# Forming the low part of a weight block on GpSimd in four pieces of 256 columns

## The diff under test

The subtraction that makes the low part is issued as four instructions of 256 columns each in place of one of 1024. Only the last of the four signals that the split is done. Nothing else is altered.

```diff
+PIECE = 256
...
                 pool.wait_ge(high_done, 2 * n)
-                pool.tensor_tensor(low, ring[:, r, :], high.bitcast(F32), ALU.subtract).then_inc(split_done, 1)
+                for k in range(0, BLK * P, PIECE):
+                    last = pool.tensor_tensor(low[:, k:k + PIECE], ring[:, r, k:k + PIECE], high[:, k:k + PIECE].bitcast(F32),
+                                              ALU.subtract)
+                last.then_inc(split_done, 1)
```

## What the kernel has to compute

```python
# first block
proj = n @ w_in                                   # gated recurrence and windowed attention
merged = sigmoid(gate_r) * (o @ w_br_rec) + sigmoid(gate_a) * (att @ w_br_att)
h = h + merged @ w_out
q = n @ w_q;  k, v = split(mem_n @ w_kv)          # cross-attention to 256 memory rows
h = h + softmax(q k^T) v @ w_o
u, g = split(n @ w_up)                            # 2 x 2816 columns
h = h + (silu(conv3(g)) * u) @ w_down
# second block: two more attentions, the same kind of gated merge, and a last norm
```

## The kernel as it stood

| | before |
|---|---|
| time, median of 3 runs | 1493.73 us |
| time of the profiled execution | 1493.52 us |
| its span in the trace | 1491.4 us |
| TensorE matmul busy | 1452.0 us (97%) |
| VectorE busy | 940.5 us (63%) |
| GpSimd busy | 832.5 us (56%) |
| L572, low part, 221 in the group | 542.1 us, 2453 ns each |
| L570, high part, 221 in the group | 235.6 us, 1066 ns each |
| L569, one column, 223 in the group | 56.9 us, 255 ns each, median 194 ns |
| TensorE busy of 360 us, from 670 to 1030 us (up and down projections) | 358.44 us |

### Profiler output for the unedited kernel

The page is one execution under the profiler, slowest core; times in us unless marked ns, Lnnn a source line. Parts: engine busy times, 40 slices in busy tenths (PEclk is TensorE's granted clock), DMA queues, the critical chain, the costliest instruction groups (busy, mean ns, idle before and its releaser), DMA issues.

```text
span 1491.4 us, 19991 instructions
## 1 busy us (share of the span) xinstructions
PE 1452.0 (97%) x6986; PEld 1147.7 (77%) x6986; DVE 940.5 (63%) x1877; ACT 452.1 (30%) x888; POOL 832.5 (56%) x675
## 2 busy tenths in 40 slices
PE   6999999999999999999999999999999999999998
PEld 5877777766788788777888888887867777667887
DVE  4667797687138423577767774234877897686146
ACT  3555342366123111321100101112343335364112
POOL 4534323443566767466777777776665434444663
PEclk9999999999999999999999999999999999999999
DMA  6221111211333333233323333334225531322331
GB/s 223 60 68 43 43 43 44 71 57 57 113 91 93 112 112 94 76 91 95 98 89 97 100 99 99 102 111 136 85 85 146 107 88 57 113 71 100 111 94 64
DMA packets 37018, 135.61 MB, mean 91 GB/s; under 512 B 4296, under 2 KB 4552, under 8 KB 36296
## 3 DMA queue, kind: packets, MB, share of 16 engines
q1 hardware_dynamic: 33264, 121.13, 26.4%
q10 hardware_dynamic: 3672, 13.35, 3.4%
HBM read 127.64 MB, written 6.82 MB: 90 GB/s over the span
## 4 chain that ended last, share of the span: by engine, by line
PE 84%; DVE 8%; issue 3%; ACT 2%; PEld 1%; POOL 1%; DMA 0%; PEldq 0%; ACTq 0%; SPq 0%; DVEq 0%; POOLq 0%
PE pair L618 24%; PE pair L620 23%; PE pair L619 23%; PE pair L907 3%; PE pair L935 3%; DVE X L1907 2%; PE pair L919 2%; PE pair L835 1%; DVE lev L1916 1%; DVE dx L2063 1%; POOL wL L572 0%; DMA hT<-xT 0%; ACT E L1369 0%; PE pair L822 0%; DVE selm L2337 0%
## 5 line engine op out<-in xcount | busy, mean ns | idle before, releaser
L572 POOL TENSOR_TENSOR wL<-ring,wH 128x1024 fp32r<-128x1024 f32 x221 | 542.1, 2453 | 18.4
L618 PE MATMUL pair<-nH,wH 128*128 128x512 f32 x1048 | 420.3, 401 | 6.3 <-DVE nL L1739 3.3
L620 PE MATMUL pair<-nH,wL 128*128 128x512 f32 x1048 | 409.5, 391 | 0.0
L619 PE MATMUL pair<-nL,wH 128*128 128x512 f32 x1048 | 409.4, 391 | 0.0
L569 POOL TENSOR_TENSOR tick<-tick 128x1 f32<-128x1 f32 x223 | 56.9, 255 | 622.2 <-PE pair L620 612.5
L618 PEld LDWEIGHTS pair<-nH,wH 128*128 128x128 f32 x1048 | 197.3, 188 | 67.2 <-issue 20.4
L570 POOL TENSOR_SCALAR wH<-ring 128x1024 fp32r<-128x1024 f32 x221 | 235.6, 1066 | 0.0
L620 PEld LDWEIGHTS pair<-nH,wL 128*128 128x128 f32 x1048 | 197.3, 188 | 42.0
L619 PEld LDWEIGHTS pair<-nL,wH 128*128 128x128 f32 x1048 | 197.5, 188 | 40.5 <-issue 1.7
L1585 ACT ACTIVATE sgb<-cv 128x512 f32<-128x512 f32 x22 | 13.9, 633 | 209.6 <-DVE cv L2246 209.6
L618 PE MATMUL pair<-aH,wH 128*128 128x512 f32 x176 | 69.1, 393 | 0.0
(11 more groups left out here) (410 smaller groups left out, 2676.7 us busy)
## 6 DMA issues: line engine op xcount, KB each, us to landing
ring<-stream SPq DMA_DIRECT2D x223, 512.0 KB, 3.5
gvec<-gv ACTq DMA_DIRECT2D x1, 2560.0 KB
hT<-xT SPq DMA_DIRECT2D x4, 512.0 KB, 5.9
x_d<-hT ACTq DMA_DIRECT2D x1, 2048.0 KB, 7.3
toep<-gvec ACTq DMA_DIRECT2D x8, 256.0 KB, 3.5
hT<-x_d ACTq DMA_DIRECT2D x1, 2048.0 KB, 7.8
out<-yo SPq DMA_DIRECT2D x4, 512.0 KB, 3.6
cD<-const_d ACTq DMA_DIRECT2D x1, 1345.0 KB, 5.9
```

The costliest lines, as they stand in the source:

```text
L572: pool.tensor_tensor(low, ring[:, r, :], high.bitcast(F32), ALU.subtract).then_inc(split_done, 1)
L618: mm(out, a[0], b[0], start=first, stop=False)
L619: mm(out, a[0], b[1], start=False, stop=False)
L620: return mm(out, a[1], b[0], start=False, stop=last)
```

## A guess before measuring

The prediction took TensorE, busy 97% of the span, to bound the kernel. Up projection 7 us, memory stage 2 us, less about 2 us at stage borders, summed to +7 us: 1501 us, range 1491 to 1511.

## On the chip

Change in run time: +0.93%.

With four pieces the kernel takes 1506.7 us, the median of 4 runs (1506.08 to 1509.97), against 1494.31 us for the kernel before (4 runs, 1491.07 to 1495.04). The ratio is 1.0093, with a 95% interval from 1.0077 to 1.0109: 12.4 us slower. The profiled execution took 1509.97 us, the slowest of the four, so its trace shows 16.8 us more span than the trace of before, about 4 us more than the medians do.

What follows compares the result with a forecast made beforehand.

Steps and rivals of the forecast that it cites:

- VectorE gets in between the pieces: Throughout the split: with four pieces VectorE should get in between them; in the up projection L2245, L2246 and L2249 stand ready.
- Four pieces cost 0.4 us more by themselves: GpSimd's low part: a piece costs 0.61 us plus 0.1 us for its start, 2.85 us for four, 0.4 more.
- Each step let in costs GpSimd some 0.55 us: Up projection: each of L2245, L2246 and L2249, if let in, costs GpSimd some 0.55 us.
- the time at which TensorE wants the split: Up projection: TensorE wants the low part at about 766.5, when the next block is released; it would end near 766.9.
- the stall of 0.3 us a gate block: Up projection: TensorE stalls about 0.3 us in each of 22 gate blocks.
- the term of 7 us: Up projection: stalls of about 0.3 us in 22 gate blocks add 7 us.
- 2 us in the memory stage: Memory stage, splits following without a pause: the 0.4 us shows perhaps five times, 2 us more.
- Shorter VectorE waits at stage borders give back 2 us: Stage borders: VectorE waits get shorter and give back about 2 us.
- VectorE gets in only once or twice, and the slack holds it: Strongest way to no loss: once or twice per split, slack of 1.7 us holds it, only shorter border waits count: 1493 us.

## Review

### Why the prediction had the mechanism and missed the size

The main cause of the 12.4 us (1494.31 to 1506.7 us): in the up projection VectorE's three convolution steps, which stand ready in a row while GpSimd forms the low part, each get in between two pieces. So the split of a gate block ends 1.77 us later than with one instruction (4.22 us for the low part against 2.45), only 1.3 us of that is spare, and TensorE loses about 0.55 us at the start of the next block, 20 times in the up projection. That is 11 us; the trace shows 11.7 us more between the first and the last gate result. With VectorE kept out of the gaps, and all four pieces left in place, the kernel took 1496.47 us; with four pieces in the up projection alone it took 1506.33 us.

The forecast was 7 us more: 7 in the up projection, 2 in the memory stage, and 2 given back at stage borders. The direction and the mechanism came out; the largest term did not.

- **"VectorE gets in between the pieces": right.** The three steps went from 2.76, 0.75 and 0.69 us to 1.10, 1.11 and 1.12. The Trainium skill (SBUF — State Buffer, Who interferes with whom) says that a VectorE instruction with two SBUF inputs contends with a GpSimd instruction that reads SBUF, and that the port pair they share is an exclusive lock. The trace agrees: with two pieces of 512 a step waits for the rest of a piece each time (1.66 and 1.67 us), with four of 256 for the rest of a shorter one (1.10).
- **"Four pieces cost 0.4 us more by themselves": right.** With VectorE held back they take 2.87 us, against 2.45 for the one instruction in the same place: 0.42 us, or 0.14 for each further instruction. I had estimated 0.1.
- **"Each step let in costs GpSimd some 0.55 us": a little high.** It was (4.22 - 2.87)/3 = 0.45 us.
- **The step that failed is the time at which TensorE wants the split, and with it the stall of 0.3 us a gate block and the term of 7 us.** I took the release of the next block, about 766.5 us in the trace of before, as that time. But the release follows the end of the old block's last matmul (766.43), while the new block's first matmul already starts at 766.27, 0.23 us after the start of that last one:

```profile
766.04 0.39 PE L620 MATMUL pair<-nH,wL 128*128 128x512 f32 x1
766.27 0.39 PE L618 MATMUL pair<-nH,wH 128*128 128x512 f32 x1
```

It also needs the signal 0.14 us earlier: in the memory stage of the trace of before, a low part that ends at 492.48 + 2.39 = 494.87 lets a matmul start at 495.01 (GpSimd, then TensorE):

```profile
492.48 2.39 POOL L572 TENSOR_TENSOR wL<-ring,wH 128x1024 fp32r<-128x1024 f32 x1
```

```profile
495.01 0.36 PE L618 MATMUL pair<-mnH,wH 128*128 128x256 f32 x1 [1.11 <-POOL wL L572]
```

The low part of that block ended at 764.82, so the spare time was 766.27 - 0.14 - 764.82 = 1.3 us, not 1.7. A stalled TensorE also loses 0.08 us as it starts again (0.31 us to its second matmul against 0.227). 1.77 - 1.31 + 0.08 is 0.54 us, nearly twice the forecast. My estimates for the pieces, high together, hid a part of that: the low part was forecast at 4.5 us.
- **"2 us in the memory stage": right in size, in part by luck.** The stretch that holds it grew by 1.9 us. I had expected 0.4 us about five times. TensorE's waits for GpSimd grew from 1.4 us in 2 to 6.2 us in 7, and other waits shrank against that. The longest, 2.45 us, stands behind a split whose pieces took 3.73 us, because VectorE got in there too.
- **"Shorter VectorE waits at stage borders give back 2 us": right in size, in one place.** The fourth attention, where TensorE had waited 2.3 us for VectorE's row maxima (L2063), became 3.1 us shorter, and with four pieces in the up projection alone it did not.
- **Not forecast: 3.1 us in the down projection.** There TensorE waits for GpSimd seven times, 2.1 us in all, where it did not wait before. It is the same mechanism with other steps: VectorE's low part of the new activation (L2278) and two sums of squares (L2270) get in at the three gaps, and the pieces take 4.18 us. That it cancels what the fourth attention gives back is chance. GpSimd, then VectorE, in the kernel after:

```profile
956.74 4.18 POOL L574 TENSOR_TENSOR wL<-ring,wH 128x256 fp32r<-128x256 f32 x4
```

```profile
956.83 1.20 DVE L2278 SCALAR_TENSOR_TENSOR uL<-hT,g,uH 128x512 fp32r<-128x512 f32 x1 [0.79 <-ACT uH L1597]
957.96 2.37 DVE L2270 TENSOR_TENSOR sums<-sums,sq 128x512 f32<-128x512 f32 x2
```

- **"VectorE gets in only once or twice, and the slack holds it": named as the other side, and true for another size.** With two pieces of 512 it gets in once, the low part takes 3.04 us, and the kernel took 1491.18 us, 0.9986 of the time before (0.9974 to 0.9999).

Left over: with VectorE held back in the up projection the kernel is still 0.21% slower. The down projection, where nothing was held, keeps 3.0 of its 3.1 us, the stretch with the memory stage its 1.9 us and the up projection 2.0 us, and the fourth attention gives 3.2 us back. In the up projection, VectorE's last products of a pair still get in at the next split: its pieces take 3.59 us instead of 2.87. At the blocks that use those splits TensorE's second matmul often comes up to 0.31 us after the first, in place of 0.227. That these small losses are the whole 2.0 us was not shown by a run of its own.

### What to carry to other kernels

When two engines exclude each other, as VectorE and GpSimd do here, cutting one's long instruction into pieces doesn't remove the waiting. It moved it here from the engine that waited to the one that was cut, once for each gap at which the other stood ready. So first see whose lateness the critical engine feels, here GpSimd's and not VectorE's, and count the spare time from the end of the producer's last instruction to the start of the consumer's first one, less the time that a signal takes, not to the event that frees the buffer. A piece size at which the gaps let in no more than the spare time holds (here two pieces and 0.6 us) can be harmless where a finer one is not.

### What the hardware showed that was not expected

- **Access alternated at the boundaries between two GpSimd pieces, though nothing stands between them.** Three ready VectorE steps got in at three gaps, one each, in 4.22 us; two of them did not get in together, although the second followed the first by 0.04 us.
- **The high part's instruction, which reads one operand from SBUF, waited for VectorE too.** In the kernel with VectorE held back it took 1.58 us in place of 1.05 when a VectorE step with two SBUF operands had started just ahead of it; GpSimd and then VectorE in that run:

```profile
767.78 1.58 POOL L571 TENSOR_SCALAR wH<-ring 128x1024 fp32r<-128x1024 f32 x1
```

```profile
767.75 0.69 DVE L2254 TENSOR_TENSOR gpad<-cv,rstd 128x512 f32<-128x512 f32 x1
```

- **A further GpSimd instruction for the same work cost 0.14 us:** (2.87 - 2.45)/3 in the up projection with VectorE held back, and (2.82 - 2.40)/3 in the down projection.
